# A ring slot of weights held from one token block to the next, in a two-layer transformer program on one core

## The chip, the core and the metric

The program runs on one core of a Trainium2 chip. The metric is the device time of one execution in microseconds (us). Three runs of the kernel before took 2160.52, 2161.69 and 2162.26 us; the median is 2161.69 us.

## What is computed

Two transformer blocks over 256 tokens of width 1024, all in fp32. The first block has two layers. Layer 0 mixes with an mLSTM, layer 1 with multi-head latent attention; after each comes a layer norm, a PEER feed-forward (each token picks 8 x 16 experts out of 16384 and reads one row of `u` and one of `v` for each), a second layer norm and a small gate (`ple`). The second block is a hybrid attention with a gated feed-forward. What matters for the change is the start of the latent attention:

```python
def mla_shared_kv(xs, w_down, kv_norm_g, w_up, cos, sin):
    ckr = xs @ w_down                                  # 1024 x (256 + 64)
    c_kv = rms_norm(ckr[..., :MLA_KV_RANK], kv_norm_g)
    kv = (c_kv @ w_up).reshape(B, S, MLA_HEADS, MLA_NOPE_DIM + MLA_V_DIM)
    ...
    k_rope = apply_rope(ckr[..., MLA_KV_RANK:], cos, sin)
    return k_nope, k_rope, v
```

and the PEER layer that follows it: queries `x @ w_q` (1024 x 2048), scores against 2 x 8 sets of 128 keys, two rounds of top 16, then a sum over 128 gathered rows per token.

## The kernel before

**Token blocks and windows.** The 256 tokens are two blocks `tb` of 128. The gathers of the experts set the frame: there are four windows, for layer 0 block 0, layer 0 block 1, layer 1 block 0 and layer 1 block 1. A window has 128 gathers, in 64 groups of two. One gather (POOL, L1493) brings for each of the 128 tokens one row of `u` and `v` together, 8 KB, so 1 MB in all, into one of eight slots of `arena`. The groups are numbered 0 to 63 here.

**What a group does.** For each of its two rows VectorE (DVE) multiplies the `u` half by the tokens and sums (`row_head`, L2225), ScalarE (ACT) applies gelu (L1508), DVE multiplies by the gate (`row_tail`, L2236), ACT scales the `v` half by it, and TensorE (PE) adds it into PSUM by eight transposes a row (`row_tail`, L683). With the transposes the slot comes free: POOL's gather of group k waits for the transposes of group k-4.

**What is woven in.** While the gathers of one block run, the dense work of the other block is done in slots, which `weave` and `weave_parts` spread over the groups: head of the group, one or two slots, tail of the group, on every engine in the same order. `next_slots(tb)` has 78 of them in 62 groups: the sum of layer 0, `ple_slots`, `mla_slots`, `attend`, `out_slots` and `pq_slots`, the PEER queries of layer 1. It runs in window 1 for block 0 and in window 2 for block 1. In `pq_slots`, slots "pq 0" to "pq 7" are TensorE's halves of the four quarters of the query weights (`pq_half`), the scores follow at "pq 3", "5", "7" and "9", ACT moves the queries and scores out of PSUM (at "pq 2" and every second slot after it), and DVE's choosing of the experts takes the slots from "pq 5" on, five for each unit of two heads. By the plan's arithmetic "pq 4" falls in group 43, "pq 5" in 44, "pq 6" in 45, "pq 7" and "pq 8" in 46 and "pq 9" in 47.

**The ring.** All dense weights come through `ring`, four slots of 16 KB per partition (2 MB in all each). TensorE's program sets the order: `take` pops the slot that has been free the longest and records a load; `last_use` gives the slot back, with the semaphore value that tells that its last matmul is done. SyncE (SP) then walks the list of loads in order (L1373): it waits until the slot's previous holder is done and issues the DMA. So SP can be ahead of TensorE by as many loads as there are slots to fill, and a load that has to wait for its slot holds all later ones.

In a window of `next_slots` the loads are, in order: `pT_wp` (1.25 MB), two halves of `ple_w_gate` (2 MB each), `kv_w_down_r` (2 MB: 256 columns and the 64 rotary ones spread four times), `b_w_dq` (1.5 MB), `kv_w_up` (2 MB), two halves of `b_w_uq_p` (1.1 MB each), two halves of `b_w_out` (2 MB each), the first and second quarter of `peer_w_q` (2 MB each), `keysT` (1 MB), and the third and fourth quarter of `peer_w_q`. `kv_w_down_r` is read at "ckv" and at "kr" of `mla_slots` (L737 on), once in each of the two windows.

The names that matter below: `take`, `load_slot`, `last_use` (PE, L393 to L415), `pq_half` and `scores` (PE), `mla_slots` (PE, L737), `queries` and `scores` (ACT, in `pq_slots`), `choose` and `gates` (DVE, L2140 to L2205), SP's loop (L1363 to L1381) and POOL's gather loop (L1483 to L1500). Every matmul goes through the helper `mm`, so its line is L387.

Of the kernel before, what the change touches and what calls it, by code (L numbers as in the profile page):

```python
# [19 lines left out]
KC = D // P  # L20
# [144 lines left out]
def program(nc, a, out, ctx, dbg):  # L165
# [5 lines left out]
    def sem(name):  # L171
        if name not in sems:
            sems[name] = ctx.enter_context(nc.semaphore(name))
        return sems[name]
# [55 lines left out]
    def moved(eng, name):  # L230
        b, k = place[name]
        eng.wait_ge(bank_free[b], k + 1)
# [126 lines left out]
    def cols(tb):  # L359
        return slice(tb * P, (tb + 1) * P)  # L360
# [3 lines left out]
    def _(pe):  # L364
# [3 lines left out]
        def open_(name):  # L368
            while n_open[0] % 8 in held:
                n_open[0] += 1  # L370
            b = n_open[0] % 8
            n_open[0] += 1
            k = uses[b]
            uses[b] += 1
            place[name] = (b, k)
            if k:
                pe.wait_ge(bank_free[b], k)
            return psum[b]
# [4 lines left out]
        def close(ins, name):  # L383
            ins.then_inc(bank_full[place[name][0]], 1)

        def mm(o, l, r, start=True, stop=True):
            return nc.tensor.matmul(o, l, r, start=start, stop=stop)  # L387
# [5 lines left out]
        def load_slot(src, kc, n, p=P):  # L393
            s = free_slots.popleft()
            parts = src if isinstance(src, list) else [src]
            rec = dict(kind="w", src=parts, slot=s, before=holder[s], kc=kc, n=n, p=p, done=None)
            holder[s] = rec
            slot_uses[s] += len(parts)
            loads.append(rec)
            return rec  # L400

        def take(src, kc, n, p=P):
            rec = load_slot(src, kc, n, p)
            s = rec["slot"]
            pe.wait_ge(slot_loaded[s], 16 * slot_uses[s])
            v = ring[0:p, s, 0:kc * n].rearrange("p (k n) -> p k n", k=kc)
            return v, rec

        def slot_done(rec, signal, n):
            rec["done"] = (signal, n)  # L410
            free_slots.append(rec["slot"])

        def last_use(rec, name):
            b, k = place[name]
            slot_done(rec, bank_full[b], k + 1)  # L415
# [34 lines left out]
        def spread(i, e):  # L450
            at = SPREAD_AT[SPREAD[i]]
            if i == 0 and e == 0:
                pe.wait_ge(sem("ln_rows"), 16 * len(SPREAD_AT))
            for half in range(2):
                nm = f"ln{i}_{e}_{half}"
                o = open_(nm)
                for c in range(4):
                    row = e * KC + half * 4 + c
                    ins = mm(o[:, c * P:(c + 1) * P], ident[at:at + 16, at + row:at + row + 1].broadcast_to([16, P]),
                             ln_rows[at:at + 16, :])  # L460
                close(ins, nm)

        def rows(w, c0, n):
            return w[:, c0:c0 + n].rearrange("(k p) n -> p k n", p=P)

        def feat(o, at, w, src, wc, ks, kc, ts=slice(0, T), m=P):
            n = ts.stop - ts.start
            for k in ks:
                ins = mm(o[0:m, at:at + n], w[:, k, wc], src[:, k, ts], k == 0, k == kc - 1)
            return ins  # L470
# [5 lines left out]
        def tok(name, src, w, ts, n, kc, wc=slice(None), ks=None):  # L476
            ks = ks or range(kc)
            o = open_(name) if ks[0] == 0 else bank(name)
            for k in ks:
                ins = mm(o[:, 0:n], src[:, k, ts], w[:, k, wc], k == 0, k == kc - 1)  # L480
            if ks[-1] == kc - 1:
                close(ins, name)

        def transposes(name, src, chunks, tb, ready, n):
            pe.wait_ge(ready, n)
            for g0 in range(0, chunks, 4):
                g1 = min(g0 + 4, chunks)
                nm = f"{name}_{tb}_{g0 // 4}"
                o = open_(nm)
                for k in range(g0, g1):  # L490
                    ins = nc.tensor.transpose(o[:, (k - g0) * P:(k - g0 + 1) * P],
                                              src[:, tb, k * P:(k + 1) * P], ident[:, :])
                close(ins, nm)

        def await_T(name, tb):
            for g in range(2):
                moved(pe, f"{name}_{tb}_{g}")
# [5 lines left out]
        w, rec = take(rows(win, A_G, 2 * H), KC, 2 * H)  # L503
# [4 lines left out]
        for nm, c0 in (("q", 0), ("k", H * QK)):  # L508
            w, rec = take(rows(win, c0, 512), KC, 512)
# [63 lines left out]
        for half in range(2):  # L573
            w, rec = take(rows(win, A_V + half * 512, 512), KC, 512)
# [72 lines left out]
        w, rec = take(rows(a["peer_w_q"][0], 0, 512), KC, 512)  # L647
# [86 lines left out]
            yield "add"  # L734


        def mla_slots(tb):  # L737
            transposes("xM", xt, KC, tb, x_ready[tb], X_PLE)
            yield "turn x"
            yield "move x"  # L740
            await_T("xM", tb)
            w, rec = take(rows(a["kv_w_down_r"], 0, 512), KC, 512)
            tok(f"ckv_{tb}", xT, w, cols(tb), KV_RANK, KC, slice(0, KV_RANK))
            yield "ckv"
            wq, rq = take(rows(a["b_w_dq"][0], 0, Q_RANK), KC, Q_RANK)
            tok(f"cq_{tb}", xT, wq, cols(tb), Q_RANK, KC, ks=range(0, 4))
            yield "cq a"
            tok(f"cq_{tb}", xT, wq, cols(tb), Q_RANK, KC, ks=range(4, 8))
            last_use(rq, f"cq_{tb}")
            yield "cq b"  # L750
            o = open_(f"kr_{tb}")
            for e in range(2):
                ins = feat(o, e * P, w, xT, slice(KV_RANK + e * P, KV_RANK + (e + 1) * P), range(KC), KC, cols(tb))
            close(ins, f"kr_{tb}")
            last_use(rec, f"kr_{tb}")
            yield "kr"
            spread(1 + 2 * tb, 0)
            yield "rms"
            spread(1 + 2 * tb, 1)
            yield "rms sqrt"  # L760
            yield "rms scale"
            pe.wait_ge(sem("c_ready"), tb + 1)
            for nm, c0, n in ((f"ckvT_{tb}", 0, 2), (f"cqT_{tb}", KV_RANK, 3)):
                o = open_(nm)
                for k in range(n):
                    ins = nc.tensor.transpose(o[:, k * P:(k + 1) * P], yt[:, tb, c0 + k * P:c0 + (k + 1) * P],
                                              ident[:, :])
                close(ins, nm)
            yield "turn c"
            yield "move c"  # L770
            moved(pe, f"ckvT_{tb}")
            moved(pe, f"cqT_{tb}")
            wu, rec = take(rows(a["kv_w_up"], 0, 2048), 2, 2048)
            for half in range(2):
                nm = f"kn_{tb}_{half}"
                o = open_(nm)
                for j in range(4):
                    h = half * 4 + j
                    ins = feat(o, j * P, wu, M["ckvT"], slice(h * 256, h * 256 + 128), range(2), 2, slice(0, P))
                close(ins, nm)  # L780
            yield "kn"
            wv = ring[:, rec["slot"], 0:4096].rearrange("p (k h e n) -> p k h e n", k=2, h=H, e=2)
            for half in range(2):
                nm = f"kvv_{tb}_{half}"
                o = open_(nm)
                for k in range(2):
                    ins = mm(o[:, :], M["ckvT"][:, k, :], wv[:, k, half * 4:half * 4 + 4, 1, :], k == 0, k == 1)
                close(ins, nm)
            last_use(rec, f"kvv_{tb}_1")
            yield "kvv"  # L790
            for half in range(2):
                w, rec = take(rows(a["b_w_uq_p"], half * 768, 768), 3, 768)
                nm = f"qn_{tb}_{half}"
                o = open_(nm)
                for j in range(4):
                    ins = feat(o, j * P, w, M["cqT"], slice(j * P, (j + 1) * P), range(3), 3, slice(0, P))
                close(ins, nm)
                nm = f"qr_{tb}_{half}"
                o = open_(nm)
                for e in range(2):  # L800
                    ins = feat(o, e * P, w, M["cqT"], slice((4 + e) * P, (5 + e) * P), range(3), 3, slice(0, P))
                close(ins, nm)
                last_use(rec, nm)
                yield f"q {half}"
            yield "move q"
            yield "rope"
# [2007 lines left out]
```

## Time and profile before

| | |
|---|---|
| median of three runs | 2161.69 us |
| profiled execution | 2167.25 us, with a span of 2165.5 us |
| PE busy | 1683.5 us, 78% |
| DVE busy | 1204.8 us, 56% |
| ACT busy | 941.6 us, 43% |
| POOL busy | 678.6 us, 31% |
| moved by DMA | 806.19 MB, 372 GB/s over the span |
| of it gathers (q0) | 544.55 MB, 61.8% of 16 engines' span |
| of it weights (q1) | 259.27 MB, 32.6% |
| mean granted TensorE clock | 0.858 |

The profile is of one execution, 5.6 us longer than the median of the runs; 1.75 us of its time lie outside the span. Times in the rows are counted from the start of the span. Busy shares are means over stages with different limits: the DMA engines are at 90% or more in 33 of 40 slices of the span; six of the other seven are among the last seven, where the gathers end. In a timeline the columns are the start, the duration, engine and line, what is written and read, the number of instructions merged, and in brackets how long the engine was idle before it and what ended that.

### The profile page before, as it was taken

What the parts mean: (1) busy time and instruction counts of PE and PEld (TensorE: products, weight loads), DVE (VectorE), ACT (ScalarE), POOL (GpSimd) and SP (SyncE); (2) the same over time, 40 slices, a digit from 0 to 9 for tenths busy, and PEclk for the clock granted to TensorE, in tenths of its full rate; (3) what the DMA queues carried; (4) which work ended last, traced back from release to release, by engine and by line L of the source; (5) the groups of instructions that cost most, each with busy time, mean ns of one, the idle gap of its engine ahead of it and who ended that gap; (6) DMA issues with size and microseconds to landing.
All of it is one profiled execution on the core that took longest, in us unless ns stands there. A gap on an engine that the chain in (4) does not pass through costs nothing.

```text
span 2165.5 us, 26905 instructions
## 1 busy us (share of the span) xinstructions
PE 1683.5 (78%) x10514; PEld 1400.2 (65%) x10514; DVE 1204.8 (56%) x3076; ACT 941.6 (43%) x1358; POOL 678.6 (31%) x629
## 2 busy tenths in 40 slices
PE   7896578665688778667797875767985976999998
PEld 5366458555567658555675764557883976588694
DVE  3588964888644556975455589654444432242212
ACT  2124554455535544454555544555653533243000
POOL 5923334234343433343333333543232321000000
PEclk9898689867798779678898976888997987999999
DMA  9979999999999999999999999999999998685975
GB/s 337 333 265 411 379 351 417 414 416 377 416 401 406 414 417 414 413 355 417 416 414 416 414 408 367 403 402 408 406 413 406 413 406 349 214 294 198 342 252 199
DMA packets 202846, 806.19 MB, mean 372 GB/s; under 512 B 12088, under 2 KB 30128, under 8 KB 136032
## 3 DMA queue, kind: packets, MB, share of 16 engines
q0 software_dynamic: 76144, 544.55, 61.8%
q1 hardware_dynamic: 126000, 259.27, 32.6%
q8 instruction: 83, 1.36, 0.3%
q10 hardware_dynamic: 576, 0.66, 0.1%
q14 instruction: 43, 0.35, 0.0%
HBM read 803.38 MB, written 1.05 MB: 371 GB/s over the span
## 4 chain that ended last, share of the span: by engine, by line
PE 42%; DMA 30%; DVE 18%; ACT 5%; issue 3%; POOL 2%; POOLq 0%; SPq 0%; DVEq 0%; ACTq 0%
PE bank L387 33%; DMA arena<-in_uv,eidx 17%; PE bank L683 9%; DVE arena L2225 7%; DMA ring<-in_w_ffn_up 4%; DMA ring<-in_w_in_2r 4%; DMA ring<-in_peer_w_q 3%; ACT arena L1508 2%; POOL arena L1493 2%; DMA ring<-in_w_out 2%; DVE y_tok L2152 2%; DVE y_tok L2148 1%; ACT L1508 1%; DMA ring<-in_a_w_in 1%; DVE y_tok L2188 1%
## 5 line engine op out<-in xcount | busy, mean ns | idle before, releaser
L683 PE MATMUL bank<-ident,arena 128*128 128x128 f32 x4096 | 658.0, 326 | 351.9 <-ACT arena L1508 351.7
L1493 POOL DMA_INDIRECT arena<-in_uv,eidx x512 | 580.7, 1134 | 1108.4 <-PE bank L683 973.3
L683 PEld LDWEIGHTS bank<-ident,arena 128*128 128x128 f32 x4096 | 585.6, 171 | 424.7 <-ACT arena L1508 410.3
L2225 DVE CUSTOM_DVE_ANT_0 arena<-arena,x_tok 128x1024 f32<-128x1024 f32 x512 | 619.4, 1224 | 411.2 <-DMA arena<-in_uv,eidx 407.8
L1508 ACT ACTIVATE arena<-arena,coef 128x1024 f32<-128x1024 f32 x512 | 559.4, 1141 | 142.9 <-DVE coef L2236 142.6
L387 PE MATMUL bank<-xT,ring 128*128 128x128 f32 (+2 forms) x3680 | 461.1, 287 | 49.0 <-DMA ring<-in_w_ffn_up 21.3
L387 PEld LDWEIGHTS bank<-xT,ring 128*128 128x128 f32 (+1 forms) x3680 | 442.3, 197 | 65.9 <-DMA ring<-in_w_ffn_up 21.8
L1508 ACT ACTIVATE glu<-dots 128x2 f32<-128x2 f32 x256 | 52.0, 203 | 533.3 <-DVE dots L2225 531.1
L387 PE MATMUL bank<-ring,xT 128*128 128x512 f32 (+3 forms) x384 | 162.7, 577 | 18.3 <-DMA ring<-in_w_in_2r 10.9
L1508 ACT ACT_TABLE_LOAD x129 | 165.5, 1283 | 3.1 <-PEq L2806 0.8
L387 PE MATMUL bank<-ring,mid_region 128*128 128x512 f32 (+2 forms) x424 | 126.1, 460 | 15.3 <-DMA ring<-in_w_out 14.9
L387 PEld LDWEIGHTS bank<-ring,xT 128*128 128x128 f32 x384 | 75.7, 203 | 90.1 <-issue 64.2
L1508 ACT ACTIVATE mid_region<-bank 128x512 f32<-128x512 f32 (+9 forms) x126 | 56.2, 465 | 164.1 <-PE bank L387 163.6
L387 PEld LDWEIGHTS bank<-ring,mid_region 128*128 128x128 f32 (+1 forms) x424 | 61.9, 183 | 66.9 <-issue 49.8
L2236 DVE TENSOR_TENSOR coef<-glu,gate 128x2 f32<-128x2 f32 x256 | 40.9, 160 | 91.4 <-ACT glu L1508 87.7
L1508 ACT ACTIVATE arena<-bank 128x512 f32<-128x512 f32 (+3 forms) x43 | 21.8, 530 | 124.7 <-PE bank L387 121.9
L387 PE MATMUL bank<-ring,arena 128*128 128x512 f32 (+1 forms) x216 | 67.8, 498 | 1.6 <-issue 1.6
L387 PE MATMUL bank<-mid_region 64*128 64x128 f32 (+6 forms) x328 | 55.8, 318 | 5.3 <-ACT mid_region L1508 5.3
L387 PEld LDWEIGHTS bank<-ring,arena 128*128 128x128 f32 (+1 forms) x216 | 30.4, 166 | 37.3 <-issue 37.2
L387 PEld LDWEIGHTS bank<-mid_region 64*128 64x128 f32 (+3 forms) x328 | 43.7, 198 | 14.6 <-issue 6.3
L1508 ACT ACTIVATE sdv<-var 128x1 f32<-128x1 f32 (+2 forms) x18 | 3.7, 204 | 112.0 <-DVE var L2478 82.9
L387 PE MATMUL bank<-mid_region,ring 128*128 128x128 f32 x336 | 43.5, 294 | 6.7 <-ACT mid_region L1508 6.7
(278 smaller groups left out, 1199.6 us busy)
## 6 DMA issues: line engine op xcount, KB each, us to landing
ring<-in_peer_w_q SPq DMA_DIRECT2D x16, 2048.0 KB, 28.8
ring<-in_w_in_2r SPq DMA_DIRECT2D x16, 2048.0 KB, 22.7
ring<-in_w_ffn_gate SPq DMA_DIRECT2D x10, 2048.0 KB, 22.6
ring<-in_w_ffn_up SPq DMA_DIRECT2D x10, 2048.0 KB, 25.6
ring<-in_w_ffn_down SPq DMA_DIRECT2D x10, 2048.0 KB, 9.6
ring<-in_ple_w_gate SPq DMA_DIRECT2D x8, 2048.0 KB, 34.7
ring<-in_a_w_in SPq DMA_DIRECT2D x6, 2048.0 KB, 14.5
arena<-in_w_ada SPq DMA_DIRECT2D x5, 2048.0 KB, 16.1
```

Source lines behind the costliest of these rows:

```text
L387: return nc.tensor.matmul(o, l, r, start=start, stop=stop)
L683: ins = nc.tensor.matmul(bank(f"pe{l}_{tb}_{c // 4}")[:, (c % 4) * P:(c % 4 + 1) * P], gath[:, s, D + c * P:D + (c + 1) * P], ident[:, :], ...
L1493: pool.indirect_dma_start(gath[:, i % SLOTS, :], None, a["uv"], bass.IndirectOffsetOnAxis(ap=eidx[:, tb, i:i + 1], axis=0)).then_inc(sem(f ...
L1508: return nc.scalar.activation(o, i, fn, **kw)
L2148: step.go(v.max(vals[:, i, lo:lo + 8], s[:, i, :]))
L2152: step.go(v.max_index(idx[:, i, lo:lo + 8], vals[:, i, lo:lo + 8], s[:, i, :]))
L2188: step(v.tensor_tensor(eq, eq, i4[:, :, e, :].unsqueeze(2).broadcast_to([P, UH, 16, 16]), ALU.mult))
L2225: v.tensor_tensor_reduce(out=gath[:, s, 0:D], in0=gath[:, s, 0:D], in1=xt[:, tb, :], scale=1.0, scalar=0.0, op0=ALU.mult, op1=ALU.add, acc ...
L2236: v.tensor_tensor(coef[:, s:s + GRP], glu[:, s:s + GRP], gate[:, tb, k * GRP:(k + 1) * GRP], ALU.mult).then_inc(sem("coef"), 1)
```

## The change

The load of `kv_w_down_r` is taken only for block 0; the view and the record are kept in a dictionary, block 1 reads the same slot, and the slot is given back only after "kr" of block 1.

```diff
+        kv_w = {}
+
         def mla_slots(tb):
             transposes("xM", xt, KC, tb, x_ready[tb], X_PLE)
             yield "turn x"
             yield "move x"
             await_T("xM", tb)
-            w, rec = take(rows(a["kv_w_down_r"], 0, 512), KC, 512)
+            if tb == 0:
+                kv_w["down"] = take(rows(a["kv_w_down_r"], 0, 512), KC, 512)
+            w, rec = kv_w["down"]
             tok(f"ckv_{tb}", xT, w, cols(tb), KV_RANK, KC, slice(0, KV_RANK))
...
             close(ins, f"kr_{tb}")
-            last_use(rec, f"kr_{tb}")
+            if tb == 1:
+                last_use(rec, f"kr_{tb}")
             yield "kr"
```

## Rows read from the trace of the kernel before

**Rows 1.** The head of the page.
```profile
span 2165.5 us, 26905 instructions
```
**Rows 2.** Stages of windows 1 and 2: bounds, length, busy by engine, clock, DMA share, GB/s.
```profile
656.00:803.00 147.00, 112.31 (x628) 94.91 (x626) 76.58 (x168) 81.96 (x124) 51.71 (x47) 0.79 1.02 412
...
843.40:848.70 5.30, 0.00 (x0) 0.00 (x0) 3.66 (x11) 1.99 (x2) 2.66 (x2) 0.79 1.02 413
...
864.00:940.00 76.00, 47.24 (x240) 42.90 (x238) 73.48 (x257) 38.99 (x49) 26.04 (x25) 0.66 1.01 407
940.00:960.00 20.00, 12.21 (x64) 10.78 (x64) 14.96 (x34) 13.10 (x17) 8.99 (x6) 0.66 0.81 287
960.00:1000.00 40.00, 27.11 (x147) 22.30 (x148) 24.89 (x46) 22.67 (x30) 17.04 (x15) 0.79 1.00 414
```
**Rows 3.** Who waited for whom, 660 to 803 us: total us, times, longest.
```profile
DVE arena L2225 <- DMA arena<-in_uv,eidx: 56.2, 35, 2.4
```
**Rows 4.** The same, 870 to 950 us: all that DVE waited for.
```profile
DVE arena L2225 <- DVE gate L2205: 0.3, 1, 0.3
DVE coef L2236 <- ACT glu L1508: 0.3, 1, 0.3
```
**Rows 5.** The chain that ended last, 800 to 880 us: start, us, what.
```profile
819.94 28.77 DMA ring<-in_peer_w_q
...
848.75 5.98 PE bank L387 x32
...
856.48 4.48 PE bank L387 x40
...
863.84 0.16 DVE coef L2236
```
**Rows 6.** Timeline of SP's queue, the loads of window 1 from the output projection on.
```profile
656.78 38.89 SPq L1373 DMA_DIRECT2D ring<-in_b_w_out  x2
701.07 0.37 SPq L1373 DMA_DIRECT2D ring<-in_peer_w_q  x1
706.84 14.49 SPq L1373 DMA_DIRECT2D ring<-in_peer_w_q  x1
778.94 0.34 SPq L1373 DMA_DIRECT2D ring<-in_keysT  x1
787.55 32.75 SPq L1373 DMA_DIRECT2D ring<-in_peer_w_q  x2
829.24 0.37 SPq L1373 DMA_DIRECT2D ring<-in_pT_wp  x1
...
865.72 0.37 SPq L1373 DMA_DIRECT2D ring<-in_kv_w_down_r  x1
```
**Rows 7.** DMA issues from 787 to 788 us: size, us to landing.
```profile
ring<-in_peer_w_q SPq DMA_DIRECT2D x1, 2048.0 KB, 27.5
```
**Rows 8.** Timeline of PE from slot "pq 4" of window 1 on.
```profile
831.68 3.74 PE L387 MATMUL bank<-xT,ring 128*128 128x128 f32 x32
...
841.47 1.91 PE L683 MATMUL bank<-ident,arena 128*128 128x128 f32 x16
848.75 5.98 PE L387 MATMUL bank<-xT,ring 128*128 128x128 f32 x32 [5.37 <-DMA ring<-in_peer_w_q]
```
**Rows 9.** DMA queues from 832 to 843 us: packets, MB, share of 16 engines.
```profile
q0 software_dynamic: 481, 3.51, 77.4%
q1 hardware_dynamic: 487, 1.00, 23.8%
```
**Rows 10.** DMA queues from 1645 to 1655 us, the end of a long wait of PE.
```profile
q1 hardware_dynamic: 1797, 3.63, 98.4%
q0 software_dynamic: 43, 0.24, 5.8%
```
**Rows 11.** Timeline of PE, the instructions after that wait.
```profile
1646.67 6.33 PE L387 MATMUL bank<-ring,mid_region 128*128 128x512 f32 x8 [14.85 <-DMA ring<-in_w_out]
```

**Rows 12.** The gathers issued from 843 to 870 us.
```profile
DMA to landing us min/median/max: 9.0/11.9/17.1
```

## The prediction

> **What bounds the kernel now.** I read the stages first, because shares over the whole span of 2165.5 us [rows 1] mix several limits. From 656 to 803 us the DMA engines are full (share 1.02, 412 GB/s) while PE and DVE have gaps, and DVE waits 56.2 us in 35 pieces for gathered rows [rows 2, 3]: bytes are time there. The same holds from 960 us on, in window 2 (1.00, 414 GB/s). Between them lies another regime: from 864 to 940 us DVE is busy 73.48 of 76 us, choosing experts beside its row products; from 870 to 950 us it never waits for a gather, and all that it waited for is 0.6 us [rows 2, 4]. From 940 to 960 us the DMA share falls to 0.81 [rows 2]: DVE frees the rows too slowly to fill the queues. So from 864 to about 960 us DVE is the bound and DMA is full only because four weight loads lie beside the gathers.
>
> Then I read the chain of waits at the seam. It goes through one weight load: the fourth quarter of the query weights is issued at 819.94 us, lands 28.77 us later, PE resumes at 848.75 and ends "pq 7" and its scores at 860.96, ACT moves the queries, and DVE, held in its tail of group 47, goes on at 863.84 us [rows 5]. Whatever moves that last moment moves the DVE-bound stretch and all behind it.
>
> **The change, part by part.**
>
> *Removed:* one load of 2048 KB, issued at 865.72 us [rows 6]. It lay in the DVE-bound stretch. I cost its removal at 0 there, hidden by DVE's 73.48 us of work; if that cover failed, it would be worth 2.10 MB / 412 GB/s = 5.1 us [rows 2]. The matmuls of "ckv" and "kr" stay as they are, SP loses one wait and one issue.
>
> *Added:* from "kr" of block 0 the ring has three slots for the other loads. Followed through `take`'s queue, each load waits for this:
>
> | load | waited for before, issued at | waits for now |
> |---|---|---|
> | output projection, first half | "kr", 656.78 | `kv_w_up` done, 695.3 |
> | second half | `kv_w_up`, 695.30 | first half of `b_w_uq_p`, 701.1 |
> | query quarters 1, 2 | 701.07, 706.84 | 706.8; first half of output, 778.9 |
> | keys | 778.94 | second half of output, 787.6 |
> | query quarter 3 | 787.55 | quarter 1 done, 819.9 |
> | query quarter 4 | 819.94 | quarter 2 done, 829.2 |
> | `pT_wp` | quarter 2 done, 829.24 | quarter 3 done |
> | `ple` halves | quarters 3 and 4 done | quarter 4 and keys done, 865.7 |
>
> The times are in [rows 6]; of a pair merged as x2 the second issue is the start plus the length less the 0.37 us of an issue. From `b_w_dq` of window 2 on both rings pair the same loads with the same slots, so window 2 keeps its order and I cost it at 0. All but one of the late loads stay hidden: quarter 2 is issued at 778.9 and the keys at 787.6, and neither is done with before 829.24, when quarter 2 is; a load takes 27.5 to 28.8 us, and the reading of a quarter twice 3.74 us beside a group's transposes [rows 5 to 8]. **Quarter 3 does not:** PE wants it at 831.68 us [rows 8], 11.7 us after its new issue.
>
> *The credit.* When PE comes to that point, 2.1 MB fewer weights have been fetched (quarter 3, whole before and half under way now, and half of the keys and of quarter 4). In a stretch where DMA is full at 412 GB/s this is 2.10 / 0.412 = 5.1 us [rows 2]. So PE arrives at 831.68 - 5.1 = 826.6 us and quarter 3 is issued at 819.94 - 5.1 = 814.8 us.
>
> *The new wait.* Quarter 3 lands 27.5 to 28.8 us after its issue if the gathers keep their part: from 832 to 843 us the weights got 1.00 MB of 4.51 [rows 9]. But a stopped PE frees no rows, and when the rows under way have landed the loads have DMA to themselves: at the end of a 14.85 us wait for a weight they moved 3.63 MB in 10 us and the gathers 0.24 [rows 10, 11]. I take the gathers dry 12 us after PE stops, that is 24 us after the issue; the rest of the load then goes four times as fast, and it lands 25 us after its issue at the least. Between 25 and 28.8 I take 26.2, nearer the dry case since rows 10 and 11 are of just such a wait: 841.0 us, 14.4 us after PE's arrival.
>
> The Trainium skill, "DMA: Bandwidth & Descriptors", section on queues, rings and completion order, says that a DMA engine takes turns between its queues packet by packet. That rule speaks against the change: a load issued late cannot overtake the gathers, and the trace agrees with the division in rows 9; by the rule alone, without the drying out, the load would take the 28.8 us end.
>
> *What is queued behind it:* on PE the transposes of group 43 and all later ones, so POOL's gathers from group 47 on; on ACT the moving of the queries of "pq 6" and "pq 8" and behind each a gelu; on DVE the tails that need those. DVE goes on with choosing and with groups 44 to 46 meanwhile, but in both kernels it is stopped in the tail of group 47 until ACT has the fourth quarter's queries, with the same work left.
>
> *The wait removed.* Quarter 4 follows quarter 3 in the queue. With the gathers dry, 2.1 MB at 387 GB/s take 5.4 us [rows 10], so it has landed by 847; PE wants it only 11.7 us of matmuls after quarter 3 (831.68 to 843.38) [rows 8]. The 5.37 us wait is gone.
>
> *The clock.* After the 5.37 us wait PE's first 32 matmuls took 5.98 us in place of 3.74, the granted clock over the wait and its surroundings being 0.79 [rows 2, 8]: the lower level, 1.2 GHz, until it rose again. After 14.85 us idle the like cost was 6.33 us, no more than that [rows 11]. So the same 2.24 us fall on "pq 4" instead of "pq 6".
>
> *The sum.* From quarter 4's arrival to DVE's release it was 863.84 - 848.75 = 15.1 us, 12.85 without the slow clock [rows 5]. Now DVE is released at 841.0 + 2.24 + 11.7 + 12.85 = 867.8 us, against 863.84: 3.95 us later, rounded to **4 us**. The ends of the landing give +2.8 and +6.6. One thing can add to it: the gather of group 48 now follows the transposes of group 44, 11.7 + 2.24 us after 841.0, at 855; DVE can want it from 868 on, 13 us later, where a gather took 9.0 to 17.1 us, in the median 11.9 [rows 12]. I count 0, and at most 4 us.
>
> The sum is a difference of two moments of the profiled execution (2167.25 us, span 2165.5). I add it to the median of the runs, 2161.69 us, which is 5.6 us under it: 2161.7 + 4.0 = **2165.7 us**. A measurement of this kernel can tell 0.2%, here 4.3 us, from no change; the forecast stands almost on that line.
>
> **The rivals.**
>
> *Bytes are time everywhere* (faster). DMA is at 1.01 to 1.02 up to 940 us and also during PE's wait (1.02) [rows 2], so a wait only reorders transfers that have to be made anyway, and 5.1 us of them are gone: 2156.6 us. The Trainium skill, "Perfetto Trace Analysis", section on the most-contended engine, says of the most occupied resource "Optimize this engine first"; by that rule this is the outcome. Against it: the load removed lay where DVE waits for nothing [rows 4], and the chain crosses the seam through PE and ACT, not through a gather [rows 5]. It decides if quarter 3 lands within 17 us of its issue, or if the DVE-bound stretch is in truth fed by gathers.
>
> *No credit* (slower). If the pace from 656 to 803 us is set by the slots' own chain and not by the bytes, PE comes at 831.68 as before, quarter 3 lands at 819.94 + 26.2 = 846.1, DVE goes on at 872.9: +9 us, 2170.7 us. For it: PE, ACT and DVE pieces stand in the chain there too. Against it: DMA has no gap.
>
> *Hidden after all.* Gathers dry out sooner, quarter 3 lands 22 us after its issue: DVE goes on at 863.6 us, no change, 2161.7 us.
>
> *The load isn't saved.* The guard is plain; then nothing changes.
>
> **How the numbers follow.** Forecast 0.55 (of it 0.27 over the 4.3 us line, 0.28 under), faster rival 0.15, no credit 0.17, hidden 0.12, not done 0.01. Slower by over 0.2%: 0.27 + 0.17 = 0.44; within: 0.28 + 0.12 + 0.01 = 0.41; faster: 0.15. The range from 2157.0 to 2171.0 reaches to both outer cases, and leaves out about half of the spread of the faster one and the upper part of that of no credit, about 0.15 together. The forecast's own range is 2164.5 to 2168.3.
>
> **What the changed profile would show.** Weights 2.1 MB less on q1. No issue of `kv_w_down_r` in window 1's end. Issues of quarters 3 and 4 at about 815 and 824, a PE wait of some 14 us before "pq 4" of window 1, q1 near 387 GB/s just after it, none before "pq 6", and in window 2 the 5 us wait as before. DVE's coefficient of group 47 at about 868 in place of 863.84, and from there a constant shift. It would be wrong if PE reached "pq 4" at 831 (no credit), if the wait were under 8 us, or if DVE waited for gathered rows between 870 and 950.

## The result, and the profile after

The changed kernel takes 2166.37 us (median of 11 runs, 2164.26 to 2169.32), the kernel before, on the same chips, 2161.48 us (11 runs, 2160.19 to 2162.77). The ratio is 1.0026, with a 95% interval of 1.0018 to 1.0035: **4.9 us slower**. The forecast was 2165.7 us. A second set, 11 runs against 23, gave 1.0019 (1.0010 to 1.0027).

The head and the queues of the page of the changed kernel:

```profile
span 2166.2 us, 26903 instructions
...
DMA packets 201807, 804.09 MB, mean 371 GB/s; under 512 B 12073, under 2 KB 30113, under 8 KB 134993
...
q1 hardware_dynamic: 124960, 257.17, 32.3%
```

The load is saved: q1 moved 257.17 MB in place of 259.27, and the bytes of the gathers are the same. The spans of the two traces, 2165.5 and 2166.2 us, say almost nothing: the profiled execution of the kernel before (2167.25 us) is 5.8 us over the median of its 11 runs, that of the changed kernel (2167.91 us) 1.5 us over its own. The traces are good for stretches inside them, and the runs for the sum.

SP's queue in the changed kernel, from the projections of window 1 on (start, length, what, how many):

```profile
685.25 6.13 SPq L1378 DMA_DIRECT2D ring<-in_b_w_out  x2
696.78 73.08 SPq L1378 DMA_DIRECT2D ring<-in_peer_w_q  x2
778.11 0.34 SPq L1378 DMA_DIRECT2D ring<-in_keysT  x1
811.13 9.26 SPq L1378 DMA_DIRECT2D ring<-in_peer_w_q  x2
850.45 0.37 SPq L1378 DMA_DIRECT2D ring<-in_pT_wp  x1
861.99 6.01 SPq L1378 DMA_DIRECT2D ring<-in_ple_w_gate  x2
997.10 0.37 SPq L1378 DMA_DIRECT2D ring<-in_b_w_dq  x1
```

Against [rows 6] each load waits for one slot more, and the third quarter of the query weights goes out at 811.13 us where it had gone at 787.55. Now TensorE from there on:

```profile
820.72 1.91 PE L683 MATMUL bank<-ident,arena 128*128 128x128 f32 x16
839.23 5.87 PE L387 MATMUL bank<-xT,ring 128*128 128x128 f32 x32 [16.60 <-DMA ring<-in_peer_w_q]
844.94 1.91 PE L683 MATMUL bank<-ident,arena 128*128 128x128 f32 x16
846.69 3.74 PE L387 MATMUL bank<-xT,ring 128*128 128x128 f32 x32
...
852.90 3.74 PE L387 MATMUL bank<-xT,ring 128*128 128x128 f32 x32
```

This answers [rows 8]. The wait before "pq 6" (5.37 us) is gone, the matmuls of 852.90 follow at once, and before "pq 4" there is a wait of 16.60 us. The chain of waits over the same seam, as [rows 5]:

```profile
811.13 28.05 DMA ring<-in_peer_w_q
839.18 0.04 issue
839.23 5.87 PE bank L387 x32
...
858.38 4.48 PE bank L387 x40
...
865.75 0.16 DVE coef L2241
```

The stages (bounds, length, busy by engine, granted clock, DMA share, GB/s), as [rows 2]:

```profile
656.00:793.00 137.00, 106.80 (x613) 89.11 (x612) 74.20 (x159) 80.02 (x121) 51.57 (x46) 0.82 1.02 415
...
822.00:839.20 17.20, 0.63 (x6) 0.39 (x4) 11.66 (x48) 4.19 (x6) 1.88 (x2) 0.63 1.02 405
839.20:864.00 24.80, 23.62 (x192) 23.43 (x192) 10.14 (x31) 5.07 (x8) 7.13 (x6) 0.91 0.71 271
864.00:940.00 76.00, 44.35 (x247) 39.89 (x248) 71.74 (x255) 40.52 (x52) 25.95 (x24) 0.68 0.99 397
```

During the wait DMA is full; after it the share is 0.71. The queues in the six microseconds from 844 to 850 us show why:

```profile
DMA packets 35, 0.29 MB, mean 48 GB/s; under 512 B 0, under 2 KB 0, under 8 KB 0
...
q0 software_dynamic: 35, 0.29, 23.2%
```

A stopped TensorE had freed no rows, so POOL could issue no gather; both query weights had landed, and `pT_wp` waited for a slot. In the kernel before, `pT_wp` was under way there already (issued at 829.24 us, [rows 6]). With three slots nothing was left to transfer, and that time of the DMA engines passed unused.

**Three stretches.** DVE's coefficient instruction runs once per group, so its starts are a clock common to all kernels. In window 1 of the changed kernel, groups 8, 43, 48 and 63:

```profile
610.21 0.16 DVE L2241 TENSOR_TENSOR coef<-glu,gate 128x2 f32<-128x2 f32 x1 [1.55 <-ACT glu L1513]
...
819.50 0.16 DVE L2241 TENSOR_TENSOR coef<-glu,gate 128x2 f32<-128x2 f32 x1 [0.27 <-ACT glu L1513]
...
871.50 0.16 DVE L2241 TENSOR_TENSOR coef<-glu,gate 128x2 f32<-128x2 f32 x1
...
960.65 0.16 DVE L2241 TENSOR_TENSOR coef<-glu,gate 128x2 f32<-128x2 f32 x1 [0.27 <-ACT glu L1513]
```

and of the kernel before:

```profile
611.02 0.16 DVE L2236 TENSOR_TENSOR coef<-glu,gate 128x2 f32<-128x2 f32 x1 [1.55 <-ACT glu L1508]
...
829.41 0.16 DVE L2236 TENSOR_TENSOR coef<-glu,gate 128x2 f32<-128x2 f32 x1 [0.27 <-ACT glu L1508]
...
869.60 0.16 DVE L2236 TENSOR_TENSOR coef<-glu,gate 128x2 f32<-128x2 f32 x1
...
959.17 0.16 DVE L2236 TENSOR_TENSOR coef<-glu,gate 128x2 f32<-128x2 f32 x1 [0.27 <-ACT glu L1508]
```

The differences of such starts, in us, for every trace of this study (the kernels are told of below):

| trace | groups 8 to 43 | 43 to 48 | 48 to 63 | window 2, 43 to 48 |
|---|---|---|---|---|
| before | 218.4 | 40.2 | 89.6 | 40.5 |
| before, again | 216.9 | 41.5 | 89.6 | 40.4 |
| small_reload | 214.9 | 40.7 | 89.6 | 40.8 |
| change | 209.3 | 52.0 | 89.1 | 39.0 |
| change, again | 210.6 | 51.0 | 89.4 | 37.8 |
| hold_reload | 211.2 | 51.8 | 89.3 | 40.0 |
| q3_late | 209.5 | 52.1 | 89.5 | 39.2 |
| hold_both | 211.2 | 50.1 | 88.5 | 50.2 |
| late_before, two traces | 217.0, 215.4 | 35.5, 35.1 | 91.7, 91.8 | 34.9, 34.9 |
| late_after, two traces | 209.5, 212.0 | 39.9, 39.6 | 89.2, 89.7 | 35.2, 35.2 |
| late_reload | 211.1 | 40.9 | 89.5 | 35.2 |
| later_after | 211.1 | 35.4 | 92.5 | 35.3 |

Between the two traces each of before and change: 217.65 against 209.95, a **credit of 7.7 us**; then 40.85 against 51.5, a **cost of 10.65**; then 89.6 against 89.25, next to nothing. Net 2.6 us by these four traces, and 4.9 and 4.2 us by the medians of the runs.

Other traces of the same code sharpen this. Up to the last load of window 1 small_reload is the kernel before, and hold_reload and hold_both are the change (in the last column hold_reload and small_reload have their own load). The means of three traces against four, in shorter stretches, in us:

| | 8 to 16 | 16 to 20 | 20 to 38 | 38 to 43 | 43 to 48 | 48 to 63 |
|---|---|---|---|---|---|---|
| four slots, 3 traces | 50.1 | 26.3 | 110.8 | 29.5 | 40.8 | 89.6 |
| slot held, 4 traces | 49.9 | 21.1 | 109.7 | 29.8 | 51.2 | 89.1 |
| q3_late, 1 trace | 49.3 | 26.4 | 108.9 | 24.8 | 52.1 | 89.5 |

By these the credit is 6.1 us, the cost 10.4, and the net 3.8 us. Most of the credit, 5.2 us, falls in one place, groups 16 to 20, where single traces take 26.2 to 26.4 us with four slots and 21.0 to 21.3 with three. It is just where the first half of the output projection is now held back (issued at 685.25 us in place of 656.78). In q3_late, where only the third quarter is held back, the like 4.7 us fall in groups 38 to 43. Both fit one load that has not yet been fetched (2.10 MB at 415 GB/s are 5.1 us); every later load is held back in its turn and hands it on to the seam. The queues agree: from group 8 to 43 the weights moved 17.21, 17.24 and 16.63 MB with four slots and 14.48, 14.71, 14.83 and 14.83 with three, the gathers 72.1 to 72.6 MB in all seven, at 413 to 416 GB/s. The rest of the differences before group 43 is no more than the same code shows by itself: groups 8 to 16 took 47.9 to 52.0 us with four slots.

### The profile page after: what moved, and what is told of

Same layout as the page of the kernel before. It is cut to its first block, busy times and chain, and to the rows that moved or that the text cites. A ratio compares the mean times of both kernels' runs of the same rounds, so it can differ in the third digit from the quotient of the medians.

```text
span 2166.2 us, 26903 instructions
## 1 busy us (share of the span) xinstructions
PE 1677.3 (77%) x10514; PEld 1393.1 (64%) x10514; DVE 1210.1 (56%) x3076; ACT 941.3 (43%) x1358; POOL 671.4 (31%) x629
## 3 DMA queue, kind: packets, MB, share of 16 engines
q1 hardware_dynamic: 124960, 257.17, 32.3%
HBM read 801.28 MB, written 1.05 MB: 370 GB/s over the span
## 4 chain that ended last, share of the span: by engine, by line
PE 40%; DMA 29%; DVE 20%; ACT 5%; issue 3%; POOL 2%; POOLq 0%; SPq 0%; DVEq 0%; ACTq 0%
PE bank L387 31%; DMA arena<-in_uv,eidx 16%; PE bank L683 9%; DVE arena L2230 7%; DMA ring<-in_w_ffn_up 4%; DMA ring<-in_w_in_2r 4%; ACT arena L1513 3%; DMA ring<-in_peer_w_q 3%; DMA ring<-in_w_out 2%; POOL arena L1498 2%; DVE y_tok L2157 2%; DVE y_tok L2153 1%; ACT L1513 1%; DMA ring<-in_a_w_in 1%; DVE arena L2014 1%
## 5 line engine op out<-in xcount | busy, mean ns | idle before, releaser
L1498 POOL DMA_INDIRECT arena<-in_uv,eidx x512 | 572.2, 1118 | 1116.3 <-PE bank L683 985.2
L387 PE MATMUL bank<-ring,mid_region 128*128 128x512 f32 (+2 forms) x424 | 128.7, 467 | 15.6 <-DMA ring<-in_w_out 15.1
```

The lines of the kernel that those rows point to most:

```text
L1498: pool.indirect_dma_start(gath[:, i % SLOTS, :], None, a["uv"], bass.IndirectOffsetOnAxis(ap=eidx[:, tb, i:i + 1], axis=0)).then_inc(sem(f ...
```

## The experiments

**Is the saved load worth anything where it lay?** In the first experiment the slot is held as in the change, but the weight is loaded anew into it.

```diff
             if tb == 0:
                 kv_w["down"] = take(rows(a["kv_w_down_r"], 0, 512), KC, 512)
+            else:
+                kv_w["down"] = retake(kv_w["down"][1], rows(a["kv_w_down_r"], 0, 512), KC, 512)
```

(`retake` records a load of the same slot that waits for "kr" of block 0.)

> The slot is held as in the change, but block 1 loads the weight anew into the held slot: three free slots, no bytes saved. Theory (the saved load lay where VectorE is the bound and is worth nothing, all of the change's +4.9 us comes from the query weights' late issue in window 1): the time of the change, 2166.4 us, within 1.5. Rival (bytes are time everywhere, the change saves 5.1 us and loses 10 elsewhere): 2171.5 us.

Measured: 2165.22 us, ratio to before 1.0014 (1.0004 to 1.0025). The load goes out just behind the `ple` halves, in the stretch where DVE is the bound:

```profile
859.81 6.01 SPq L1393 DMA_DIRECT2D ring<-in_ple_w_gate  x2
865.87 0.74 SPq L1393 DMA_DIRECT2D ring<-in_kv_w_down_r  x1
```

With 2.1 MB more than the change it is no slower than it (1.0014 for 1.0026 and 1.0019), and its groups 48 to 63 take 89.3 us. The rival's 2171.5 is excluded.

The converse: four slots as before, and the second load cut to an eighth.

```diff
-            w, rec = take(rows(a["kv_w_down_r"], 0, 512), KC, 512)
+            if tb == 0:
+                w, rec = take(rows(a["kv_w_down_r"], 0, 512), KC, 512)
+            else:
+                _, rec = take(rows(a["kv_w_down_r"], 0, 512)[:, 0:1, :], 1, 512)
+                w = ring[0:P, rec["slot"], 0:KC * 512].rearrange("p (k n) -> p k n", k=KC)
```

> The kernel before with four free slots and the same order of loads, but block 1's load of the down projection is cut to 128 of its 1024 rows (0.25 MB for 2 MB); the rest of its product reads what the slot held, so block 1's latent is not the reference's. Theory: no change, 2161.5 us, within 1.5. Rival (bytes are time): 1.84 MB at 412 GB/s, 4.5 us less, 2157.0 us.

Measured: 2160.73 us, ratio 0.9994 (0.9985 to 1.0003). The rival's 0.9979 lies outside the interval. Removing 1.84 MB of the 2.1 without touching the slots gives at most 3.2 us by the interval, and 1.3 us by the ratio; nothing at all is inside the interval too.

**Is one late quarter the whole cost?**

```diff
                 key_w[j] = take(rows(a["peer_w_q"][l], j * 512, 512), KC, 512)
+                if (l, tb, j) == (1, 0, 2):
+                    key_w[j][1]["before"] = key_w[0][1]
```

> The kernel before, four slots, two loads of the down projection; only the third quarter of window 1's query weights has to wait until the first is read, as in the change. Theory: that one wait is the whole cost, and its credit comes with it (the quarter is gone from the DMA-bound stretch): TensorE waits some 14 us before pq 4 and the time is that of the change, 2166 us, within 1.5. Rival (the cost is in the output and earlier query weights that also come later): 2161.5 us, or with the late quarter but without the deferral's credit 2170.

Measured: 2166.03 us, ratio 1.0012 (1.0003 to 1.0022). TensorE in it:

```profile
838.21 2.08 PE L387 MATMUL bank<-xT,ring 128*128 128x128 f32 x8 [13.81 <-DMA ring<-in_peer_w_q]
```

(The view ends at 840 us and counts only the first eight matmuls after the wait.) A single wait put into the kernel before makes the change's two stretches again, credit and cost: 209.5 and 52.1 us. None of the other loads that the change delays is needed for them. The runs are less sharp: by the ratio q3_late is 2.6 us slower than the kernel before (0.6 to 4.8), the change 4.9 and 4.2 by its medians, so a cost of one or two us from the other late loads is not excluded.

**Does a second seam cost the same again?** The slot is given back only when the fourth quarter of window 2 has been read.

```diff
-            if tb == 1:
-                last_use(rec, f"kr_{tb}")
             yield "kr"
...
                 last_use(rec, f"pq{l}_{tb}_{j}")
+                if (l, tb, j) == (1, 1, 3):
+                    last_use(kv_w["down"][1], f"pq{l}_{tb}_{j}")
```

> The slot is held on, until the fourth quarter of the query weights of window 2 is read: three free slots at both seams. Theory (one seam costs 4 to 5 us): a second wait of some 14 us before slot pq 4, now in window 2, and 4 to 5 us more than the change, 2171 us. Rival (a delay at a seam is made good by later slack, and the change's cost is something of its own, such as its first block): no more than 1 us over the change, 2166 to 2167.5 us.

Measured: 2172.08 us (5 runs, 2166.25 to 2173.8), ratio 1.0045 (1.0031 to 1.0058): about twice the change's distance. The five groups at window 2's seam take 50.2 us in place of 40.5, a cost of 9.8, and groups 0 to 43 of window 2 take 256.6 us in place of 262.3, a credit of 5.7. All that TensorE waited for a query weight in the two windows is (total us, times, longest)

```profile
PE bank L387 <- DMA ring<-in_peer_w_q: 30.8, 2, 15.6
```

The rival, that the second window makes good what the first lost, falls.

**Giving the wait room.** DVE chooses the experts of heads 4 to 7 only at "pq 15" and "pq 20". Here the third quarter moves to "pq 6" and "7", the fourth to "pq 10" and "11", and their scores after them, in both windows.

```diff
+QUARTERS = (0, 2, 6, 10)
...
-                if i < 8:
-                    pq_half(l, tb, i // 2, i % 2)
-                if i % 2 == 1 and 0 <= (i - 3) // 2 < 4:
-                    scores(l, tb, (i - 3) // 2)
+                for j, at in enumerate(QUARTERS):
+                    if i in (at, at + 1):
+                        pq_half(l, tb, j, i - at)
+                for j, at in enumerate(QUARTERS):
+                    if i == at + 3:
+                        scores(l, tb, j)
```

and the same on ACT, two and four slots after each quarter.

> The kernel before, with the third quarter of the query weights read in slots pq 6 and 7 and the fourth in pq 10 and 11 (scores three slots after each), in both next windows; VectorE needs their scores only at pq 15 and pq 20. Theory (VectorE's release at each seam hangs on the weights, 5.4 us of wait and 2.2 of slow clock each): the wait of TensorE is gone in both windows and 4 to 7 us are saved at each seam, 2150 to 2155 us. Rival (the seam is held by the gathers as well): 2160 to 2162 us.

Measured: 2153.8 us (5 runs), and 2151.9 in the repetition; both times the ratio is 0.9962 (0.9949 to 0.9975). TensorE waits for no query weight any more, and both seams shorten from 40.85 and 40.45 us to 35.3 and 34.9. So the seams of the kernel before were themselves held by a weight, by some 5 us each; 2 us come back in groups 48 to 63 of window 1 (91.75 for 89.6).

With the held slot:

> The change with the same later slots for the third and fourth quarter. Theory (the change's only cost is that wait, and it is given room here): no wait over 3 us before any quarter, and the time is that of late_before or up to 3 us under it, 2148 to 2155 us. Rival (three slots cost on their own): 4 to 5 us over late_before.

Measured: 2150.07 us, 0.9942 (0.9929 to 0.9955). The wait was not gone, as I had expected, but 9.89 us long, and the chain still ran through it:

```profile
837.33 2.93 PE L388 MATMUL bank<-xT,ring 128*128 128x128 f32 x12 [9.89 <-DMA ring<-in_peer_w_q]
```

(This view too ends at 840 us.) The seam of window 1 took 39.9 us, some 4.5 us longer than with four slots in the same places.

The repetitions, to tell the two apart:

> late_before once more, since it and late_after differ by only 3.7 us with five runs each. Theory: 2153.8 us, within 1.5, and 3 to 4 us over late_after beside it. Rival (the difference was chance): within 1 us of late_after.

> late_after once more on the same chip as late_before2. Theory: 2150 us, within 1.5. Rival: within 1 us of late_before2.

Measured: 2151.9 us (0.9962) and 2152.19 us (0.9954, 0.9942 to 0.9967). The 3.7 us between them did not come back: both medians lie outside the 1.5 us that I had allowed, and within 1 us of each other, as the rival had it. So with the quarters in these slots the held slot is worth between nothing and 4 us; not settled.

> late_after with the down projection loaded anew into the held slot for block 1: late quarters, three free slots in window 1, and no bytes saved. Theory (what late_after gained on late_before is the deferral of a query weight out of the DMA-bound stretch, not the saved load): the time of late_after, 2150 us, within 1.5. Rival (it is the saved 2.1 MB): 2154 to 2155 us, as late_before.

Measured: 2153.84 us, 0.9962 (0.9949 to 0.9975), by its number the rival's. But late_after2 beside it was at 2152.19, and the intervals overlap. Its first three stretches are those of the two traces of late_after within 1.6 us. Whether the saved bytes are worth anything here, up to some 4 us, stays open.

**The last step.** The third quarter at "pq 8" and "9", the fourth at "pq 12" and "13".

```diff
-QUARTERS = (0, 2, 6, 10)
+QUARTERS = (0, 2, 8, 12)
```

> The change with the third quarter in slots pq 8 and 9 and the fourth in pq 12 and 13. In late_after TensorE still waited 9.9 us for the third quarter at pq 6 and the five groups from 43 to 48 of window 1 took 39.8 us against 35.5 in late_before. Theory (that wait still holds VectorE up): no wait of TensorE for a weight over 3 us in window 1 and 3 to 4 us under late_after, 2146 to 2147 us. Rival (VectorE has the rows of only so many groups, the wait lies beside its work): 2149 to 2151 us.

Measured: **2147.48 us** (5 runs, 2144.55 to 2148.42), ratio 0.9929 (0.9917 to 0.9942), 14.7 us under the kernel before beside it and some 19 under the change. It is 2.6 us under late_after and 4.7 under its repetition, where 3 to 4 had been expected. What TensorE waited for in both windows:

```profile
PE bank L388 <- ACT mid_region L1516: 7.1, 3, 3.3
PE bank L388 <- DMA ring<-in_peer_w_q: 0.7, 1, 0.7
```

The seam takes 35.4 us with three slots, and the credit (211.1 us) stays. This is the version that beats both. The kernel before with these later slots was not run, so how much of the last step belongs to the held slot is not known.

**The two kernels again.**

> The kernel before once more, for a second trace of it: its profiled execution was 5.6 us over its median. Both theories: 2161.5 us, ratio 1.000; the seam of window 1 (coefficient of group 47) shows how much it moves from one execution to the next, I expect within 2 us.

> The changed kernel once more, for a second trace on the same chip as the one before it. Both theories: 2166.4 us. Theory: against the trace of the kernel before beside it, about 5 us are lost between pq 4 and the coefficient of group 48 of window 1, after a credit of 5 to 10 us before it, and the rest of the shift stays to the end. Rival (the loss is in window 2 or later): the shift at the start of window 2 is within 1 us of zero and grows after it.

Measured: 2162.39 us (ratio 0.9999, 0.9989 to 1.0009) and 2166.24 us. The coefficient of group 47 stood 4.2 us earlier in the second trace of before, not within 2, but the traces were 4.0 us apart already at group 8; from group 8 to group 63 they differ by 0.2 us. The shift of change against before at the start of window 2 is 1.2 us in this pair and 0.6 in the first, less than the seam's 2.6, and the rest of the medians' 4 to 5 us can't be placed in single traces: in window 2, from group 0 to 63, the two traces of the change are 1.5 us shorter than those of before, and at the end of the span the second pair stands the other way round, 2162.6 us against 2164.7.

## Why the prediction was right

- **What bounds which stretch.** Right. From group 48 to 63 eleven of the fourteen traces take 88.5 to 89.7 us, with the load (89.6, 89.3), with an eighth of it (89.6) and without (89.1, 89.4); only the three in which the seam had no wait for a weight of over 0.7 us take 91.7 to 92.5 (why was not tested). DVE waited 0.6 us from 870 to 950 us in the changed kernel too:

```profile
DVE arena L2230 <- DVE gate L2210: 0.3, 1, 0.3
DVE coef L2241 <- ACT glu L1513: 0.3, 1, 0.3
```

- **Removed load at 0.** Right as far as the runs can tell: hold_reload is no slower than the change, and small_reload leaves at most 3.2 us.
- **Which load turns late.** Right: quarter 3 alone. The keys and quarter 2 landed at 803 and 798 us and were read 14 us or more later.
- **The credit, 5.1 us.** Right in sign and about right in size: 5.2 us at groups 16 to 20, 6.1 us up to group 43 over seven traces, 7.7 by the two pairs. "No credit" falls. Two things in it were not right. The forecast put it down to quarter 3, with parts of the keys and of quarter 4; it arose 25 groups earlier, at the output projection, and was handed on. And its own parts, half of quarter 3, half of the keys and half of quarter 4, add up to 1.05 + 0.52 + 1.05 = 2.6 MB and not to 2.1; the traces have 2.3 MB fewer of weights.
- **DVE's path.** In part wrong: DVE was to go on up to the tail of group 47. It was stopped in the tail of group 46 already, for 13.36 us, and once more in that of 47:

```profile
854.22 0.16 DVE L2241 TENSOR_TENSOR coef<-glu,gate 128x2 f32<-128x2 f32 x1 [13.36 <-ACT glu L1513]
```

  There it had 2.77 us to spare (4.55 in the kernel before), so the release at group 47 did not hang on it. The gather of group 48, to which up to 4 us had been allowed, added nothing: from the coefficient of group 47 to that of 48 it was 5.75 us (5.76 before).
- **The wait, 14.4 us.** 16.60 and 15.6 us in the two traces. The landing took 28.05 and 27.09 us against the 26.2 taken, inside the ends of 25 and 28.8; so this term was 1 to 2 us short. The gathers did dry out as forecast, 24 us after the issue. From 835 to 839 us the queues moved

```profile
q1 hardware_dynamic: 641, 1.29, 86.7%
q0 software_dynamic: 45, 0.28, 17.0%
```

  What failed is "quarter 4 follows quarter 3 in the queue": q1 moved 3.20 MB between the issue of quarter 3 and its landing, and quarter 3 has 2.10.
- **The clock, 2.24 us once.** Right: 5.87 us for the first 32 matmuls against 3.74 after a wait of 16.60 us. The granted clock over the wait was 0.63; it fell to its lower level of 1.2 GHz while TensorE waited, and rose after work had resumed. The forecast's second witness was misread: the 6.33 us of [rows 11] are the whole time of eight larger matmuls, which take 3.60 us at 1654.59 us in the same trace, so the loss there was 2.7 us.
- **From the landing to DVE's release, 26.8 us.** 26.5 us (839.23 to 865.75).
- **The sum, +4 us.** Over the seven traces the cost was 10.4 us for 9.1 and the credit 6.1 for 5.1: two errors of about 1 us each that cancel, so that the sum is nearer than its terms, and that is luck. These traces give 3.8 us, the two pairs alone 2.6, the medians 4.9 and 4.2. The two results, 0.26% and 0.19%, lie on both sides of the 0.2% line, as the forecast allowed.
- **After the seam, "a constant shift" and in window 2 "the 5 us wait as before".** Not shown. The shift was 0.6 and 1.2 us at the start of window 2, less than at the seam, and TensorE's wait there was 3.7 and 2.0 us for 5.2 and 5.1.
- **Bytes are time everywhere** (0.15). It failed where the rows above show it: a wait reorders transfers only while there are transfers to make, and from 844 to 850 us there were none.

## What to carry to other kernels

Read what a slot of a ring is worth at the load that has the least slack, not in the bytes that holding it saves; a saved load pays nothing if it lay beside another engine's bound. If a weight's arrival is on the chain, look whether its consumer needs to come that early: here moving one quarter by two slots and one by four gained 8 to 10 us where the change lost 4 to 5. And where runs scatter by 4 us, compare stretches between two fixed instructions inside the traces, and sums only over many runs. Keep the stretches short: with the same code 35 groups took 214.9 to 218.4 us, and the four groups that held the credit 26.2 to 26.4.

## What was not expected of the hardware

Two loads of 2 MB on one queue landed in the order of their issue (issued at 811.13 and 820.02 us, landed at 839.18 and 844.38), but were not moved one after the other: from 803 to 811 us the queue moved nothing, and between 811 and 839 us the queue passed 3.20 MB, where the first load has 2.10:

```profile
q1 hardware_dynamic: 1580, 3.20, 30.4%
```

The Trainium skill, "DMA: Bandwidth & Descriptors", section "Two DMAs through the same engine are not ordered", says that "nothing at all orders DMAs across the 16 engines"; the trace agrees with it as far as it goes: 1.10 MB of the second load had passed before the first had landed. And a wait three times as long (16.60 for 5.37 us) cost the same 2.1 to 2.2 us of slow matmuls after it.
